# Past keys on VectorE, and the second half of two norms turned behind the next product's first piece

## The chip, the cores and the metric

The kernel runs on the eight cores of one Trainium2 chip, one program on all of them. Each core computes 64 of the 512 output rows, and no core waits for another. A core has TensorE (PE; its weight loads are shown as PEld), VectorE (DVE), ScalarE (ACT), GpSimd (POOL) and SyncE (SP), which here issues every DMA. The metric is the device time of the slowest core in microseconds.

## The reference

A trunk of two layers on 512 tokens of width 1024. Layer 0 mixes with a gated linear recurrence (HGRN2, 4 heads) beside a Conformer convolution, layer 1 with windowed attention. After the mixer each layer has cross-attention into 256 memory tokens and a SwiGLU block, each behind an RMSNorm and with a plain residual:

```python
def rmsnorm(x, g):
    y = x32 * lax.rsqrt(jnp.mean(x32 * x32, axis=-1, keepdims=True) + EPS)
    return (y * g.astype(jnp.float32)).astype(x.dtype)
...
    state = jnp.exp(b_last[:, :, 0, :, None]) * state + jnp.einsum(
        'bhsk,bhsv->bhkv', k_c * jnp.exp(b_last - b_c), v_c)
...
for l in range(DEPTH):
    ...
    x = x + mix
    x = x + memory_cross_attention(rmsnorm(x, norm_xattn[l]), memn, ...)
    x = x + swiglu_ffn(rmsnorm(x, norm_ffn[l]), ffn_w_in[l], ffn_w_out[l])
return rmsnorm(x, norm_final)
```

## The kernel before

A core takes the 512 tokens that end with its own 64. For layer 0 these are four groups of 128 tokens; the last (`OWN` = 3) is computed in full, the three before it only for what the recurrence needs.

**Products and the weight stream.** The weights come as one stream of 128 units, nearly all of 1 MB, each 4 tiles of 128x512 (`w_raw`, `w_extra`, `w_pairs`: different slots, one kind of data). Up to the end of layer 0 a product (`gemm`) is made of three: ScalarE writes the high part `w_hi` of a unit (L414), VectorE the rest `w_lo` (L420), and TensorE multiplies hi by hi, hi by lo and lo by hi (L581 to L583), 12 matmuls of 512 columns to a unit of four tiles, reading the activations as `a_hi` and `a_lo`. `w_hi` and `w_lo` have a ring of 4 units: a unit can be split when TensorE is through with the unit 4 places before it. Layer 1 multiplies in float32 without splitting (`direct`, L600, L603).

**Queues.** Each engine works through its own list in the order in which the code calls it; semaphores tie them together. SyncE issues the units in order, each when its slot is free: in layer 0 a slot is free when VectorE has split the unit that was in it. The fourth pair of units of the SwiGLU (`FI0_3`) goes to slots that held `XO01`, and is thus issued once VectorE has split `XO01`, the last weights ahead of norm 2. In layer 1 a slot is free when TensorE has used it.

**The recurrence.** ScalarE writes decays `exp(...)` into `scratch` (L1153). GpSimd multiplies the keys of three past groups by them (L1895), and then makes the arguments of seven levels of the recurrence (L1889), the first three at once. VectorE meanwhile works through a convolution of 31 taps, four instructions of 128x128 each (L1514), then writes `m_lo` (L1467, the normed memory read from PSUM), and splits `K00`. TensorE's state products (L750) wait for three past keys and for four pairs of `m_lo`.

**The output product and its inputs.** `EO0` and `EO1` are the halves of layer 0's output product. Their input is the mix, transposed by TensorE into `aux_ps` in two halves; ScalarE copies a half to `a_hi` (L1054), VectorE subtracts to get `a_lo` (L1603). ScalarE also copies the memory's values out of PSUM (`mem_value`, to `mem_v`).

**The norms.** Norm 1 stands between `EO0`, `EO1` and the query product `XQ00`, `XQ01`; norm 2 between `XO00`, `XO01` and `FI0_0`, `FI0_1`. For each half, VectorE adds the product to `x` (`residual`, L1618), TensorE transposes four tiles (`norm_turn`, L536), VectorE multiplies by the norm's weights into `gained` (`norm_gain`, L1627), ScalarE copies that to `a_hi`, and VectorE makes `a_lo` (L1634). The row's scale is applied behind the product. The next product is done in four pieces of one unit each: first half of the input for both outputs, then second half for both. TensorE's list is: `EO1` first unit, turn half 0, `EO1` second unit, turn half 1, then the four pieces.

## Time and profile before

| | us |
|---|---|
| median of the two timed runs | 517.34 (516.67 and 518.0) |
| the profiled execution | 519.11 |
| its span, core 4 (the slowest) | 517.6 |
| spans of the other cores | 508.8 to 517.0; core 6: 514.1 |
| PE busy in the span of core 4 | 460.8 (89%) |
| DVE, ACT, POOL busy | 278.9, 230.1, 39.8 |
| HBM read | 139.30 MB |

The table is of one execution; the time of the profiled execution is 1.5 us longer than the longest span. Matmuls overlap, so that a row's duration is longer than the distance to the next. Brackets at a row's end give how long the engine had been idle and who released it. A row with xN stands for N instructions in succession.

### The profile page before, as it was taken

The numbers are of one execution on the slowest core, as the hardware profiler recorded it, in microseconds if no ns is written. First come the engines' busy times: TensorE is split into PE (matmuls) and PEld (weight loads), VectorE is DVE, ScalarE is ACT, GpSimd is POOL, SyncE is SP. The second block draws the span as 40 slices with busy tenths as digits, with TensorE's granted clock in tenths as the row PEclk, the third lists the DMA queues.
The fourth block names the chain that finished last, engine by engine and source line by source line (L and its number), as shares of the span: only waits on it lengthen the run. The fifth ranks groups of instructions, "written<-read, shape, count | busy, mean of one in ns | idle before, by whom it ended". The sixth has DMA issues, their size and how long they took to land.

```text
span 517.6 us, 7675 instructions; the slowest of 8 cores (508.8 to 517.6 us)
## 1 busy us (share of the span) xinstructions
PE 460.8 (89%) x2651; PEld 347.8 (67%) x2651; DVE 278.9 (54%) x385; ACT 230.1 (44%) x306; POOL 39.8 (8%) x29
## 2 busy tenths in 40 slices
PE   0999999949996799979899999998999999999972
PEld 0877777849995578858688888644559646666641
DVE  2546999987985866377999979104110010110001
ACT  3679777545434756557868765104101010211100
POOL 0000004862210000000000000100000000000000
PEclk9999999979999989989999999999999997999998
DMA  7997884454642899289999999999999995999991
GB/s 210 294 315 300 263 240 139 86 177 138 217 146 98 298 322 339 99 255 324 339 339 344 343 286 329 336 345 345 341 347 342 320 317 184 318 335 342 341 333 40
DMA packets 21829, 140.05 MB, mean 271 GB/s; under 512 B 2464, under 2 KB 3360, under 8 KB 6048
## 3 DMA queue, kind: packets, MB, share of 16 engines
q1 hardware_dynamic: 21792, 139.57, 82.4%
q8 instruction: 22, 0.36, 0.3%
q14 instruction: 15, 0.12, 0.1%
HBM read 139.30 MB, written 0.26 MB: 270 GB/s over the span
## 4 chain that ended last, share of the span: by engine, by line
PE 68%; issue 9%; DVE 9%; DMA 7%; ACT 5%; POOL 1%; DVEq 0%; POOLq 0%; ACTq 0%; SPq 0%
PE gemm_ps L600 13%; PE gemm_ps L581 11%; PE gemm_ps L583 10%; PE gemm_ps L582 10%; PE gemm_ps L603 6%; DMA w_pairs<-in_stream 6%; DVE w_lo L420 4%; PE aux_ps L536 3%; PE gemm_ps L618 3%; ACT w_hi L414 1%; PE aux_ps L885 1%; PE aux_ps L734 1%; DMA xt_raw<-in_x_feat 1%; PE gemm_ps L576 1%; PE gemm_ps L577 1%
## 5 line engine op out<-in xcount | busy, mean ns | idle before, releaser
L420 DVE TENSOR_TENSOR w_lo<-w_raw,w_hi 128x2048 fp32r<-128x2048 f32 (+1 forms) x42 | 90.8, 2172 | 12.7 <-ACT w_hi L414 12.4
L414 ACT ACTIVATE w_hi<-w_raw 128x2048 fp32r<-128x2048 f32 (+1 forms) x42 | 74.1, 1787 | 6.4 <-PE gemm_ps L583 4.5
L420 DVE TENSOR_TENSOR w_lo<-w_extra,w_hi 128x2048 fp32r<-128x2048 f32 x26 | 59.3, 2286 | 7.8 <-ACT w_hi L414 7.0
L581 PE MATMUL gemm_ps<-w_hi,a_hi 128*128 128x512 f32 x136 | 55.9, 411 | 5.1 <-DVE a_lo L1603 4.3
L581 PE MATMUL gemm_ps<-w_hi,xt_hi 128*128 128x512 f32 x112 | 46.2, 412 | 14.8 <-DVE w_lo L420 14.6
L582 PE MATMUL gemm_ps<-w_lo,a_hi 128*128 128x512 f32 x136 | 54.0, 397 | 0.0
L583 PE MATMUL gemm_ps<-w_hi,a_lo 128*128 128x512 f32 x136 | 53.9, 396 | 0.0
L414 ACT ACTIVATE w_hi<-w_extra 128x2048 fp32r<-128x2048 f32 x26 | 49.7, 1910 | 4.9 <-PE gemm_ps L583 4.9
L1870 POOL TENSOR_TENSOR stat<-stat,minus_half 128x1 f32<-128x1 f32 (+2 forms) x11 | 11.2, 1016 | 452.8 <-DVE stat L1666 177.0
L600 PE MATMUL gemm_ps<-w_pairs,a_full 128*64 128x256 f32 x368 | 44.8, 397 | 0.1
L583 PE MATMUL gemm_ps<-w_hi,xt_lo 128*128 128x512 f32 x112 | 44.7, 399 | 0.0
L582 PE MATMUL gemm_ps<-w_lo,xt_hi 128*128 128x512 f32 x112 | 44.6, 398 | 0.0
L600 PEld LDWEIGHTS gemm_ps<-w_pairs,a_full 128*64 128x64 f32 x368 | 26.8, 143 | 14.5 <-issue 3.4
L581 PEld LDWEIGHTS gemm_ps<-w_hi,xt_hi 128*128 128x128 f32 x112 | 21.7, 194 | 21.1 <-issue 16.8
L1514 DVE SCALAR_TENSOR_TENSOR arena<-arena,vec 128x128 f32<-128x128 f32 x120 | 35.7, 371 | 0.0
L581 PEld LDWEIGHTS gemm_ps<-w_hi,a_hi 128*128 128x128 f32 x136 | 26.3, 193 | 11.6 <-issue 6.5
L583 PEld LDWEIGHTS gemm_ps<-w_hi,a_lo 128*128 128x128 f32 x136 | 26.1, 192 | 5.8
L582 PEld LDWEIGHTS gemm_ps<-w_lo,a_hi 128*128 128x128 f32 x136 | 26.3, 193 | 5.0
L1054 ACT ACTIVATE arena<-aux_ps 128x512 f32<-128x512 f32 (+1 forms) x17 | 8.4, 508 | 40.1 <-PE aux_ps L536 33.8
L536 PEld LDWEIGHTS aux_ps<-ident,arena 128*128 128x128 f32 x103 | 12.4, 140 | 19.7 <-issue 17.7
L536 PE MATMUL aux_ps<-ident,arena 128*128 128x128 f32 x103 | 19.2, 282 | 6.8 <-DVE arena L1763 2.3
L582 PEld LDWEIGHTS gemm_ps<-w_lo,xt_hi 128*128 128x128 f32 x112 | 21.7, 194 | 4.8 <-issue 0.5
(224 smaller groups left out, 753.1 us busy)
## 6 DMA issues: line engine op xcount, KB each, us to landing
w_raw<-in_stream SPq DMA_DIRECT2D x52, 1024.0 KB, 10.7
w_extra<-in_stream SPq DMA_DIRECT2D x38, 1024.0 KB, 11.6
w_pairs<-in_stream SPq DMA_DIRECT2D x30, 1024.0 KB, 22.2
w_raw<-in_stream SPq DMA_DIRECT2D x6, 512.0 KB, 10.1
xt_raw<-in_x_feat SPq DMA_DIRECT2D x4, 512.0 KB, 9.7
arena<-in_x_tok SPq DMA_DIRECT2D x2, 1024.0 KB, 17.3
mem_tok<-in_mem SPq DMA_DIRECT2D x1, 1024.0 KB, 9.7
w_pairs<-in_stream SPq DMA_DIRECT2D x2, 512.0 KB, 26.3
```

What stands on the lines that cost most here:

```text
L414: nc.scalar.activation(w_hi[:, pair, 0:kt], home(u)[:, 0:kt], ACT.Copy).then_inc(w_hi_ready, 1)
L420: nc.vector.tensor_tensor(w_lo[:, pair, 0:kt], home(u)[:, 0:kt], w_hi[:, pair, 0:kt].bitcast(F32), ALU.subtract).then_inc(w_lo_ready, 1)
L536: return nc.tensor.transpose(o, i_, ident[:, :] if idn is None else idn)
L581: nc.tensor.matmul(o, hi(k), w_hi[:, slot, n], start=first, stop=False)
L582: nc.tensor.matmul(o, hi(k), w_lo[:, slot, n], start=False, stop=False)
L583: mm = nc.tensor.matmul(o, lo(k), w_hi[:, slot, n], start=False, stop=last)
L600: mm = nc.tensor.matmul(bank[CHUNK * b:CHUNK * b + CHUNK, 0:256], src(k), w[:, folded(b)], start=first, stop=last)
L603: mm = nc.tensor.matmul(bank[:, :], src(k), w, start=first, stop=last)
L618: mm = nc.tensor.matmul(bank[:, c * P + b * CHUNK:c * P + b * CHUNK + CHUNK], w[:, 2 * b + d, c * P:c * P + P], y_qt[:, t:t + CHUNK], star ...
L1054: return nc.scalar.activation(o, i_, ACT.Copy, **kw)
L1514: ins = stt(conv_y[:, c], u, w, conv_y[:, c], ALU.mult, ALU.add)
L1870: tt(dst, src, minus_half[:, 0:n], ALU.pow).then_inc(s(signal), 1)
```

## The change

Three past keys go from GpSimd to VectorE, one behind the conv's taps 6 to 8 and two behind taps 9 to 12. In both norms, TensorE transposes the second half after the next product's first piece. `norm_gain` and `gained` are gone: ScalarE and VectorE read the transposes in PSUM and apply the norm's weights (one column of `vec` per tile of 128) themselves, in four instructions of 128x128 each. At `EO0`, ScalarE copies the first half of `a_hi` before it splits `EO0`'s second unit and before it copies the memory's values.

```diff
--- before.py
+++ after.py
@@ -359,7 +359,7 @@
         f_silu, f_act = carve(late, 2, 256), carve(late + 512, 2, 256)
         silu1, act1 = carve(late, 2, P), carve(late + 256, 2, P)
         x_fold = carve(late + 512, N)
-        gained, squares = carve(late, 2, N), carve(late + 1024, N)
+        squares = carve(late + 1024, N)
         fold_own, fold_sum = lev_mask[:, 0], lev_mask[:, 1]
         x_q, x_qt, x_p, x_pt = (carve(1024 * n, 1024) for n in range(4))
         s_kv, s_kt, s_q = carve(0, N), carve(512, 2, P), carve(768, N)
@@ -822,6 +822,8 @@
                 for u in range(2):
                     for n in range(2):
                         gemm(f"XQ0{n}", 0, own, halves("a_ready", 0) if n == 0 else None, units=(u,))
+                        if u == n == 0:
+                            norm_turn(1, 1)
                 for half in range(2):
                     wait_taken(pe, f"XQ0{half}")
                     for c in range(4):
@@ -865,7 +867,6 @@
                 gemm("XO01", 0, own, units=(0,))
                 norm_turn(2, 0)
                 gemm("XO01", 0, own, units=(1,))
-                norm_turn(2, 1)
 
             def cross_attention_1():
                 direct("XQ10", 0, own_rows, halves("a_ready", 6))
@@ -933,6 +934,8 @@
                 for u in range(2):
                     for n in range(2):
                         gemm(f"FI0_{n}", 0, own, halves("a_ready", 2) if n == 0 else None, units=(u,))
+                        if u == n == 0:
+                            norm_turn(2, 1)
                 turn(0)
                 for n in range(2, FI):
                     gemm(f"FI0_{n}", 0, own)
@@ -1032,7 +1035,6 @@
             gemm("EO1", 0, own, units=(0,))
             norm_turn(1, 0)
             gemm("EO1", 0, own, units=(1,))
-            norm_turn(1, 1)
             cross_attention_0()
             ffn_0()
             window_attention()
@@ -1224,12 +1226,12 @@
             act.wait_ge(s("ln_squared"), 1)
             act.wait_ge(s("conv_normed"), 1)
             nc.scalar.activation(scratch[:, 3], conv_mix, ACT.Tanh).then_inc(s("conv_tanh"), 1)
-            mem_value(0, 0)
-            hi_through("EO0", 1)
             for half in range(2):
                 act.wait_ge(s("mix_ps"), half + 1)
                 copy(a_hi[:, 4 * half:4 * half + 4], by_head(aux_ps[half][:, :])).then_inc(s("mix_hi"), 1)
                 if half == 0:
+                    hi_through("EO0", 1)
+                    mem_value(0, 0)
                     mem_value(0, 1)
 
             def square(n, half):
@@ -1243,8 +1245,11 @@
 
             def norm_hi(n, half):
 
-                act.wait_ge(s("gained"), 2 * (n - 1) + half + 1)
-                copy(a_hi[:, 4 * half:4 * half + 4], by_tile(gained[:, half], P)).then_inc(s("a_hi_ready"), 1)
+                act.wait_ge(s("x_turned"), 2 * (n - 1) + half + 1)
+                for c in range(4):
+                    ins = copy(a_hi[:, 4 * half + c], aux_ps[half][:, c * P:(c + 1) * P],
+                               scale=column(NORM_GAIN[n] + 4 * half + c))
+                ins.then_inc(s("a_hi_ready"), 1)
 
             def query(half):
                 copy(x_q[:, half * N:half * N + N], wait_done(act, f"XQ0{half}")[:, :]).then_inc(taken_by["a"], 1)
@@ -1373,8 +1378,8 @@
             hi_through("XQ00", 0)
             norm_hi(1, 0)
             hi_through("XQ01", 0)
+            hi_through("XQ00", 1)
             square(1, 0)
-            hi_through("XQ00", 1)
             norm_hi(1, 1)
             hi_through("XQ01", 1)
             square(1, 1)
@@ -1397,8 +1402,8 @@
             hi_through("FI0_0", 0)
             norm_hi(2, 0)
             hi_through("FI0_1", 0)
+            hi_through("FI0_0", 1)
             square(2, 0)
-            hi_through("FI0_0", 1)
             norm_hi(2, 1)
             hi_through("FI0_1", 1)
             square(2, 1)
@@ -1521,7 +1526,17 @@
             dve.wait_ge(s("mem_squared"), MT)
             ts(mem_ms, mem_ss, 1.0 / D, EPS, ALU.mult, ALU.add).then_inc(s("mem_ms"), 1)
             lo_through("g")
-            conv_taps(6, 20)
+            def past_key(g):
+                dve.wait_ge(s("decay_exp"), g + 1)
+                dve.wait_ge(s("key_ready"), 1)
+                tt(key[:, g], key[:, g], scratch[:, g], ALU.mult).then_inc(s("past_keys"), 1)
+
+            conv_taps(6, 9)
+            past_key(0)
+            conv_taps(9, 13)
+            past_key(1)
+            past_key(2)
+            conv_taps(13, 20)
             dve.wait_ge(s("qe_exp"), 1)
             dve.wait_ge(s("qt_ready"), 1)
             tt(qe_t, qe_t, q_t, ALU.mult).then_inc(s("qe_ready"), 1)
@@ -1621,18 +1636,14 @@
                 own = x_fold[:, folded(half)]
                 tt(own, wait_done(dve, f"{name}{half}")[:, 0:256], own, ALU.add).then_inc(taken_by["v"], 1)
 
-            def norm_gain(n, half):
-
-                dve.wait_ge(s("x_turned"), 2 * (n - 1) + half + 1)
-                tt(by_tile(gained[:, half], P), by_tile(aux_ps[half][:, :], P),
-                   tile_columns(NORM_GAIN[n] + 4 * half, 4, P), ALU.mult).then_inc(s("gained"), 1)
-
             def norm_lo(n, half):
 
                 dve.wait_ge(s("a_hi_ready"), 2 * (n - 1) + half + 1)
-                k = slice(4 * half, 4 * half + 4)
-                tt(a_lo[:, k], by_tile(gained[:, half], P), a_hi[:, k].bitcast(F32),
-                   ALU.subtract).then_inc(s("a_ready"), 1)
+                for c in range(4):
+                    k = 4 * half + c
+                    ins = stt(a_lo[:, k], aux_ps[half][:, c * P:(c + 1) * P], column(NORM_GAIN[n] + k),
+                              a_hi[:, k].bitcast(F32), ALU.mult, ALU.subtract)
+                ins.then_inc(s("a_ready"), 1)
 
             def norm_full(half):
 
@@ -1819,14 +1830,12 @@
             lo_through("EO1", 1)
             dve.wait_ge(s("x_landed"), 16)
             residual("EO", 0)
-            norm_gain(1, 0)
             lo_through("XQ00", 0)
             norm_lo(1, 0)
+            residual("EO", 1)
             lo_through("XQ01", 0)
-            residual("EO", 1)
-            norm_gain(1, 1)
+            lo_through("XQ00", 1)
             norm_lo(1, 1)
-            lo_through("XQ00", 1)
             lo_through("XQ01", 1)
             norm_scale(1)
             lo_through("V01", 0)
@@ -1839,14 +1848,12 @@
             lo_through("XO01", 0)
             lo_through("XO01", 1)
             residual("XO0", 0)
-            norm_gain(2, 0)
             lo_through("FI0_0", 0)
             norm_lo(2, 0)
+            residual("XO0", 1)
             lo_through("FI0_1", 0)
-            residual("XO0", 1)
-            norm_gain(2, 1)
+            lo_through("FI0_0", 1)
             norm_lo(2, 1)
-            lo_through("FI0_0", 1)
             lo_through("FI0_1", 1)
             norm_scale(2)
             ffn_0()
@@ -1888,11 +1895,6 @@
                 mid = b[:, :, size - 1:size].to_broadcast([P, HEADS * P // (2 * size), 2 * size])
                 tt(e, b, mid, ALU.subtract).then_inc(s("lev_arg"), 1)
 
-            for g in range(OWN):
-
-                pool.wait_ge(s("decay_exp"), g + 1)
-                pool.wait_ge(s("key_ready"), 1)
-                tt(key[:, g], key[:, g], scratch[:, g], ALU.mult).then_inc(s("past_keys"), 1)
             pool.wait_ge(s("past_keys"), OWN)
             pool.wait_ge(s("bt_ready"), 1)
             level(0)
```

VectorE between the taps and the splits of `K00`, before (`arena<-arena,vec` are conv taps, `m_lo` the memory's low part):

```order
L420 TENSOR_TENSOR w_lo<-w_raw,w_hi 128x2048 x2
L1514 SCALAR_TENSOR_TENSOR arena<-arena,vec 128x128 x56
L1527 TENSOR_TENSOR arena<-arena 128x512
L1467 SCALAR_TENSOR_TENSOR m_lo<-aux_ps,vec,m_hi 128x256 x4
L420 TENSOR_TENSOR w_lo<-w_raw,w_hi 128x2048 x2
L1546 TENSOR_TENSOR arena<-aux_ps,ident 128x512
L1467 SCALAR_TENSOR_TENSOR m_lo<-aux_ps,vec,m_hi 128x256 x4
```

and now:

```order
L420 TENSOR_TENSOR w_lo<-w_raw,w_hi 128x2048 x2
L1519 SCALAR_TENSOR_TENSOR arena<-arena,vec 128x128 x12
L1532 TENSOR_TENSOR arena<-arena,scratch 128x512
L1519 SCALAR_TENSOR_TENSOR arena<-arena,vec 128x128 x16
L1532 TENSOR_TENSOR arena<-arena,scratch 128x512 x2
L1519 SCALAR_TENSOR_TENSOR arena<-arena,vec 128x128 x28
L1542 TENSOR_TENSOR arena<-arena 128x512
L1472 SCALAR_TENSOR_TENSOR m_lo<-aux_ps,vec,m_hi 128x256 x4
L420 TENSOR_TENSOR w_lo<-w_raw,w_hi 128x2048 x2
L1561 TENSOR_TENSOR arena<-aux_ps,ident 128x512
L1472 SCALAR_TENSOR_TENSOR m_lo<-aux_ps,vec,m_hi 128x256 x4
```

The taps stand in three groups, with one past key (`arena<-arena,scratch`) behind the first and two behind the second.

VectorE in norm 1, from the last split of `EO1`, before (L1618 is the residual, L1627 `norm_gain`, L1634 `norm_lo`, `w_lo` the splits of `XQ00` and `XQ01`):

```order
L420 TENSOR_TENSOR w_lo<-w_raw,w_hi 128x2048
L1618 TENSOR_TENSOR x<-gemm_ps,x 128x512
L1627 TENSOR_TENSOR arena<-aux_ps,vec 128x512
L420 TENSOR_TENSOR w_lo<-w_raw,w_hi 128x2048
L1634 TENSOR_TENSOR a_lo<-arena,a_hi 128x512
L420 TENSOR_TENSOR w_lo<-w_raw,w_hi 128x2048
L1618 TENSOR_TENSOR x<-gemm_ps,x 128x512
L1627 TENSOR_TENSOR arena<-aux_ps,vec 128x512
L1634 TENSOR_TENSOR a_lo<-arena,a_hi 128x512
L420 TENSOR_TENSOR w_lo<-w_raw,w_hi 128x2048
L420 TENSOR_TENSOR w_lo<-w_extra_56,w_hi 128x2048
```

and now (L1633 the residual, L1644 `norm_lo`):

```order
L420 TENSOR_TENSOR w_lo<-w_raw,w_hi 128x2048
L1633 TENSOR_TENSOR x<-gemm_ps,x 128x512
L420 TENSOR_TENSOR w_lo<-w_raw,w_hi 128x2048
L1644 SCALAR_TENSOR_TENSOR a_lo<-aux_ps,vec,a_hi 128x128 x4
L1633 TENSOR_TENSOR x<-gemm_ps,x 128x512
L420 TENSOR_TENSOR w_lo<-w_raw,w_hi 128x2048 x2
L1644 SCALAR_TENSOR_TENSOR a_lo<-aux_ps,vec,a_hi 128x128 x4
L420 TENSOR_TENSOR w_lo<-w_extra_56,w_hi 128x2048
```

The residual of the second half stands one split earlier, both `norm_gain` are gone, each `norm_lo` is four instructions, and two splits stand between residual and the second `norm_lo`. Norm 2 is moved in the same way.

ScalarE from the tanh of the conv's mix on, before (`a_hi<-aux_ps` are the halves of the mix, `mem_v` the memory's values, `a_hi<-arena` norm 1's first half):

```order
L1226 ACTIVATE scratch<-arena 128x512
L1054 ACTIVATE mem_v_46<-gemm_ps 128x512
L414 ACTIVATE w_hi<-w_extra_56 128x2048
L1054 ACTIVATE a_hi<-aux_ps 128x512
L1054 ACTIVATE mem_v_46<-gemm_ps 128x512
L1054 ACTIVATE a_hi<-aux_ps 128x512
L414 ACTIVATE w_hi<-w_extra_57 128x2048
L414 ACTIVATE w_hi<-w_raw 128x2048 x2
L1054 ACTIVATE a_hi<-arena 128x512
L414 ACTIVATE w_hi<-w_raw 128x2048
L1242 ACTIVATE arena,stat<-x 128x512
L414 ACTIVATE w_hi<-w_raw 128x2048
```

and now:

```order
L1228 ACTIVATE scratch<-arena 128x512
L1056 ACTIVATE a_hi<-aux_ps 128x512
L414 ACTIVATE w_hi<-w_extra_56 128x2048
L1056 ACTIVATE mem_v_46<-gemm_ps 128x512 x2
L1056 ACTIVATE a_hi<-aux_ps 128x512
L414 ACTIVATE w_hi<-w_extra_57 128x2048
L414 ACTIVATE w_hi<-w_raw 128x2048 x2
L1056 ACTIVATE a_hi<-aux_ps,vec 128x128 x4
L414 ACTIVATE w_hi<-w_raw 128x2048 x2
L1244 ACTIVATE arena,stat<-x 128x512
L1056 ACTIVATE a_hi<-aux_ps,vec 128x128 x4
```

The first copy of `a_hi` stands ahead of `mem_v` and of a split, both copies of `mem_v` behind that split; in norm 1, two splits stand in a row ahead of the square of `x`, which `arena,stat<-x` is.

## Rows read from the trace of the kernel before

**Rows 1.** The page's forty slices of 12.9 us: busy tenths of PE and of the DMA engines.

```profile
PE   0999999949996799979899999998999999999972
DMA  7997884454642899289999999999999995999991
```

**Rows 2.** Timeline of PE: start us, us, engine line op, [idle before <-releaser].

```profile
112.10 1.19 PE L750 MATMUL aux_ps<-arena 128*128 128x128 f32 x4 [6.63 <-DVE m_lo L1467]
163.18 0.47 PE L581 MATMUL gemm_ps<-w_hi,a_hi 128*128 128x512 f32 x1 [2.69 <-DVE a_lo L1603]
181.93 0.78 PE L536 MATMUL aux_ps<-ident,x 128*128 128x128 f32 x4 [4.10 <-DVE x L1618]
230.67 1.09 PE L536 MATMUL aux_ps<-ident,x 128*128 128x128 f32 x4 [3.78 <-DVE x L1618]
```

**Rows 3.** Timeline of ACT at `EO0`, same columns.

```profile
158.84 0.63 ACT L1226 ACTIVATE scratch<-arena 128x512 f32<-128x512 f32 x1 [3.95 <-DVE arena L1598]
159.38 0.58 ACT L1054 ACTIVATE mem_v<-gemm_ps 128x512 f32<-128x512 f32 x1
159.85 1.90 ACT L414 ACTIVATE w_hi<-w_extra 128x2048 fp32r<-128x2048 f32 x1
161.65 0.59 ACT L1054 ACTIVATE a_hi<-aux_ps 128x512 fp32r<-128x512 f32 x1
```

**Rows 4.** Timeline of DVE in norm 1 (three rows) and norm 2.

```profile
173.63 0.68 DVE L1618 TENSOR_TENSOR x<-gemm_ps,x 128x512 f32<-128x512 f32 x1
175.80 2.28 DVE L420 TENSOR_TENSOR w_lo<-w_raw,w_hi 128x2048 fp32r<-128x2048 f32 x1
181.10 0.68 DVE L1618 TENSOR_TENSOR x<-gemm_ps,x 128x512 f32<-128x512 f32 x1
229.84 0.68 DVE L1618 TENSOR_TENSOR x<-gemm_ps,x 128x512 f32<-128x512 f32 x1
```

**Rows 5.** Chain of waits in norm 1: start us, us, what.

```profile
183.14 0.43 PE gemm_ps L582
186.22 0.23 PE gemm_ps L581
```

**Rows 6.** Timeline of ACT: a 128x128 read of PSUM.

```profile
148.67 0.28 ACT L1219 ACTIVATE arena<-aux_ps 128x128 f32<-128x128 f32 x1 [1.40 <-PE aux_ps L777]
```

**Rows 7.** Line L1514 (conv taps): duration ns min/median/max, first and last start.

```profile
L1514 DVE SCALAR_TENSOR_TENSOR arena<-arena,vec x56: 334/340/1394, 85.7 to 101.2; 128x128 f32<-128x128 f32 x56
```

**Rows 8.** Timeline of DVE, taps to `K00`.

```profile
85.73 15.85 DVE L1514 SCALAR_TENSOR_TENSOR arena<-arena,vec 128x128 f32<-128x128 f32 x56
102.11 1.65 DVE L1467 SCALAR_TENSOR_TENSOR m_lo<-aux_ps,vec,m_hi 128x256 fp32r<-128x256 f32 x4
103.68 6.12 DVE L420 TENSOR_TENSOR w_lo<-w_raw,w_hi 128x2048 fp32r<-128x2048 f32 x2
110.31 1.64 DVE L1467 SCALAR_TENSOR_TENSOR m_lo<-aux_ps,vec,m_hi 128x256 fp32r<-128x256 f32 x4
```

**Rows 9.** Timeline of POOL (GpSimd) in the same stretch.

```profile
86.36 1.41 POOL L1895 TENSOR_TENSOR arena<-arena,scratch 128x512 f32<-128x512 f32 x1
91.92 11.42 POOL L1895 TENSOR_TENSOR arena<-arena,scratch 128x512 f32<-128x512 f32 x1 [4.15 <-ACT scratch L1153]
104.79 6.95 POOL L1889 TENSOR_TENSOR scratch<-arena 128x512 f32<-128x512 f32 x3 [0.20 <-POOL arena L1895]
```

**Rows 10.** Windows, 425 to 450 us, cores 4 and 6.

```profile
core 4: us, PE busy (x) PEld busy (x) DVE busy (x) ACT busy (x) POOL busy (x), PEclk, DMA share, GB/s
425.00:450.00 25.00, 23.67 (x175) 16.46 (x177) 2.65 (x8) 3.97 (x10) 0.54 (x1) 0.86 0.74 239
...
core 6: us, PE busy (x) PEld busy (x) DVE busy (x) ACT busy (x) POOL busy (x), PEclk, DMA share, GB/s
425.00:450.00 25.00, 23.26 (x198) 15.48 (x197) 3.25 (x8) 3.97 (x10) 0.54 (x1) 1.00 0.89 287
```

**Rows 11.** Chain of waits at the end.

```profile
476.36 30.21 DMA w_pairs<-in_stream
```

## The prediction

> **What bounds the kernel now.** I read the page's forty slices first, then the timelines of TensorE and of its two suppliers, then the DMA. All times are of core 4, the slowest.
>
> TensorE is busy in nine tenths of most slices; in the stages that the change touches, it waits. Four places carry the argument [rows 2]. At 112.10 it has idled 6.63 us for VectorE's `m_lo`, before the state products. At 163.18 it has idled 2.69 us for `a_lo`, before the first output piece `EO0`. At 181.93 it has idled 4.10 us for VectorE's residual `x`, before the transposes of norm 1's second half, and at 230.67 it has idled 3.78 us for the same thing in norm 2. After the two longest of these, matmuls first go at the lower of the clock's levels (1.2 GHz): a 512-column one took 0.43 us at 183.14 and 0.23 us at 186.22 [rows 5].
>
> The second bound is the weight stream. The DMA row has a 2 in slice 16 (207 to 220 us), 9 from then on, one 5 in slice 33 (427 to 440 us), and 9 again almost to the end [rows 1]. The chain of waits ends in 30.21 us of one transfer [rows 11]. So from about 220 us the end is the restart of the stream, plus the stream, plus what it idles around 433 us. That idle time is 0.26 x 25 = 6.5 us on core 4 and 0.11 x 25 = 2.8 us on core 6 [rows 10]. The restart hangs on the splitting of `XO01`, which lies ahead of norm 2. So what is won before 220 us moves stream and TensorE together; what norm 2 wins moves TensorE alone, and is worth at the end only as much as the idle around 433 us.
>
> **Past keys on VectorE.** GpSimd's three products leave [rows 9]; VectorE gets three `tensor_tensor` of 128x512 between conv taps. One such took 0.68 us [rows 4], so +2.0 us ahead of `m_lo`, for which TensorE idles at 112.10. Given back: one tap took 1394 ns where the median is 340 [rows 7], in the stretch where GpSimd's first key got through in 1.41 us [rows 9]: -1.05. No wait is added: the second key's decay was ready at 91.9 (GpSimd started then, released by ScalarE), and VectorE comes to it after 28 taps at 15.85/56 = 0.28 us and one key, at 85.7 + 7.9 + 0.7 = 94.3 [rows 8]. The two splits of `K00` took 6.12 us [rows 8] where one alone takes 2.28 [rows 4]: 1.6 us go to GpSimd. GpSimd's `level` products still come; they can start at about 96 us, but a GpSimd product that started at 91.92 among the taps ended only 11.42 us later [rows 9], so I let them pass where `m_lo` reads PSUM and at the splits, as now. I take **+1.0**. Bounds: -0.6 if the splits get their 1.6 us back, +2.5 if all three levels (1.05 each) block taps as well. TensorE is busy from 112.10 on, so it all passes on.
>
> The Trainium skill bears on this (page "SBUF — State Buffer", section "SBUF: two separate sides"): VectorE with two SBUF inputs and GpSimd contend for one port pair, an exclusive lock, and whichever starts first holds it for its whole instruction. Taken as it stands, GpSimd would get in after one tap; the row at 91.92 shows it shut out through dozens, so here the measurement decides. It is a rival below.
>
> **ScalarE at `EO0`.** Now the copy of `a_hi` starts at 161.65, behind the `mem_v` copy (159.38) and the split (159.85) [rows 3]. Its row shows no idle time before it, so its input was there already, and it moves ahead of both, to 159.38: -2.27. `a_lo` and `EO0` follow in a chain of fixed pieces, and TensorE's idle 2.69 us is larger than that. The split of `EO0`'s second unit now starts at 159.9, the same as before, so it is no later. The displaced `mem_v` copy is next wanted when `XQ00` opens its bank near 175: free. **-2.3**; bounds 0 and -2.7.
>
> **Norm 1.** Removed: two `norm_gain` on VectorE; four copies and four `a_lo` pieces of 128x128 take the place of one of each per half. On ScalarE a 128x128 PSUM read is 0.28 us [rows 6], so 4 x 0.28 = 1.1 against 0.60 for the 512 columns at 161.65 [rows 3]. On VectorE a tap of that size goes every 0.28 us [rows 8], so 1.1 against 0.68. The walk, in the times of before: `EO1` ends at 181.93 - 4.10 = 177.83. VectorE is through with residual 0 at 174.3 [rows 4], splits `XQ00`'s first unit (2.2) by 176.5, writes four `a_lo` by 177.6: the first piece starts at once, at 177.9, and 12 x 0.227 later is at 180.6. The residual, which was queued behind a split until 181.10 [rows 4], now goes at 178.0; the transposes follow the piece, to 181.1, with no wait. The split of `XQ01`'s first unit ends at 181.0: TensorE 181.1 to 183.9. ScalarE's four copies end at 182.2; VectorE, after the next split (183.2), writes `a_lo` by 184.3: TensorE waits 0.5, then 184.4 to 187.1. The last split ends at 186.5, before it is wanted; the last piece ends at 189.9. Before, 48 matmuls from 182.7 with some eight at 0.43 ended at 182.7 + 48 x 0.227 + 8 x 0.2 = 195.2. **-5.2**; half of it is the idle and transposes, and 1.6 the low clock. Bounds -3 and -6.
>
> **Norm 2** is the same turn. Idle 3.78 us, the transposes at 1.09 us, some five slow matmuls; against that the same wait of 0.5 and a wait of 0.6 for `f_act`, since ScalarE's table load and silu now come while VectorE is splitting. **-4.6** for TensorE; bounds -3 and -5.5.
>
> **Sum.** TensorE on core 4: +1.0 - 2.3 - 5.2 - 4.6 = -11.1. The restart of the stream: -6.5. Core 4 has 6.5 us of idle to swallow norm 2's 4.6, so it ends at 517.6 - 11.1 = 506.5. Core 6 ends at 514.1 - 6.5 - 2.8 = 504.8, so core 4 stays the slowest. The profiled execution, 519.11 us, would be 508.0; the median of the two timed runs, 517.34, lies 1.8 below it, so 506.2. In such a run the slowest core may have idle time nearer to core 6's, which gives -9.3 and 508.0. Between the two I put **507.0 us**, right on the 2% line (0.98 x 517.34 = 507.0). About 2% is what a measurement of this kernel can tell from no change.
>
> **Rivals.**
> - *The stream keeps norm 2's gain.* For it: the 9s from slice 17 on, and core 6's 2.8 us. Against: core 4's and the end's idle. Gain 6.5 to 9.3: 508.0 to 510.8. Chance 0.30.
> - *The port comes free.* With the keys gone, the levels pass in the 1.65 us in which `m_lo` reads PSUM, and the splits go at 2.28: 1.6 less, 505.4. For it: the 6.12 us. Against: three levels of over 1 us don't fit. Chance 0.12.
> - *GpSimd gets in after one tap,* and the levels block taps for 3 x 1.05 us while the splits get 1.6 back: +1.5, 508.5. For it: the one tap of 1394 ns. Against: 11.42 us. Chance 0.07. This is what the lock rule of the page "SBUF — State Buffer" gives.
> - *Small pieces are dear.* If 128x128 costs what 128x512 does (0.60, 0.68), the second half's `a_hi` and `a_lo` come about 3 us later in each norm: 511 to 513. Against: the rows of 0.28. Chance 0.08.
> - *Slower: the low clock.* TensorE works in `XQ0` and `FI0` with several short waits in place of one long wait each. If that keeps the clock at 1.2 GHz, each of the 96 matmuls costs 0.2 us more. It decides from about 52 of them (10.3 us) on: 517.5, and 526 with all. Against: the long wait before 181.93 cost some eight slow matmuls only, and the new waits are shorter. Chance 0.03.
>
> **Chances.** The forecast has 0.40. Below 507.0 lie half of it, the free port, and a part of the stream's case: faster by over 2% 0.45; within 2% 0.52; slower 0.03. Range 503.5 to 511.5: from the free port with the bounds of norm 1 and `EO0` together, up to the stream keeping everything, with the dear pieces' upper half left out.
>
> **What would show it.** At the state products, TensorE's wait about 7.6 us, and three 0.68 us products among VectorE's taps. At `EO0`, a wait under 1 us. In both norms no wait for `x` at the transposes, one wait of about 0.5 us for `a_lo`, and a full granted clock. From 425 to 450 us a DMA share of 0.9 or more on all cores, and more TensorE waits for `w_pairs` at the end. I am wrong if `a_lo` comes over 2 us after the first piece's end, if the `K00` splits change by more than 1 us, or if the DMA idles as before around 433 us.

## The result, and the profile after

The median of the changed kernel's 11 executions was 524.0 us (506.47 to 540.88), that of 10 executions of the kernel before beside them 525.8 us (516.45 to 552.71). In eight of the eleven, and in five of the ten, some cores had a lower granted clock for part of the span (in the rows below 0.92 against 0.98 over the span, and some 17 us more), so the medians say little, and what follows compares the executions and cores without it. The ratio of those executions is 0.9802, with an interval of 0.9774 to 0.9830: a gain of 10.2 us is clear, on which side of 2% it lies is not. Applied to the 517.34 us of before this is 507.1 us, and the changed kernel's three took 506.47, 507.54 and 508.88. The forecast was 507.0, but it was a forecast of the median, and 524.0 lies outside its range of 503.5 to 511.5.

Spans and mean granted clock of the profiled execution, taken with these times:

```profile
core 1: 504.6 us, clock 0.979
...
core 4: 521.0 us, clock 0.921
...
core 6: 503.9 us, clock 0.975
```

Rows of the changed kernel are from core 1 where no other core is named. Where two kernels are compared by their spans, it is the mean over all cores of all executions whose mean granted clock was 0.96 or more (cores at full clock, below), with the standard error of that mean (cores of one execution are not quite independent, so it is somewhat too small).

The timeline of TensorE, every place that answers to one of [rows 2] (columns as there), and the last transposes ahead of the second halves of `XQ0` and of the feed-forward's first activations:

```profile
113.04 3.32 PE L750 MATMUL aux_ps<-arena 128*128 128x128 f32 x14 [6.93 <-DVE m_lo L1472]
161.94 0.47 PE L581 MATMUL gemm_ps<-w_hi,a_hi 128*128 128x512 f32 x1 [0.41 <-DVE a_lo L1618]
167.00 0.47 PE L581 MATMUL gemm_ps<-w_hi,a_hi 128*128 128x512 f32 x1 [1.64 <-DVE a_lo L1618]
179.40 0.60 PE L536 MATMUL aux_ps<-ident,x 128*128 128x128 f32 x4
182.96 0.47 PE L581 MATMUL gemm_ps<-w_hi,a_hi 128*128 128x512 f32 x1 [0.19 <-DVE a_lo L1644]
189.52 0.63 PE L536 MATMUL aux_ps<-ident,arena 128*128 128x128 f32 x4 [0.40 <-ACT arena L1056]
226.95 0.47 PE L581 MATMUL gemm_ps<-w_hi,a_hi 128*128 128x512 f32 x1 [0.27 <-DVE a_lo L1644]
233.31 0.41 PE L536 MATMUL aux_ps<-ident,arena 128*128 128x128 f32 x2 [0.67 <-DVE arena L1726]
246.59 0.41 PE L536 MATMUL aux_ps<-ident,arena 128*128 128x128 f32 x2 [1.32 <-DVE arena L1726]
```

The same later places in the kernel before, core 4:

```profile
168.25 0.47 PE L581 MATMUL gemm_ps<-w_hi,a_hi 128*128 128x512 f32 x1 [1.63 <-DVE a_lo L1603]
195.90 0.63 PE L536 MATMUL aux_ps<-ident,arena 128*128 128x128 f32 x4 [0.40 <-ACT arena L1054]
257.06 0.41 PE L536 MATMUL aux_ps<-ident,arena 128*128 128x128 f32 x2 [1.35 <-DVE arena L1715]
```

Read as distances between rows, core 4 before against core 1 now, these price the steps. From the state products to `EO0`: 163.18 - 112.10 = 51.08 before [rows 2], 161.94 - 113.04 = 48.90 now, **-2.2**. The wait of 2.69 us is 0.41; the one at the second half, 1.63, is as it was. From `EO0` to the second transposes behind `XQ0`: 195.90 - 163.18 = 32.72, now 189.52 - 161.94 = 27.58, **-5.1**. The transposes of `x` at 179.40 wait for nothing, and the matmuls behind them follow each other at 0.23 us, none at 0.43. From there to 257.06: 61.16, now 246.59 - 189.52 = 57.07, **-4.1**. Ahead of the state products the wait is 6.93 us, against 6.63 on core 4 [rows 2].

Core 4 is the mild case of before at `EO0`. Windows (columns as in [rows 10]) from the first matmul of `EO0` to the one at its second half, core 1 and then core 4, both of before:

```profile
162.40:169.10 6.70, 5.03 (x16) 3.84 (x17) 3.41 (x3) 1.51 (x2) 0.00 (x0) 0.75 0.27 88
```

```profile
163.10:168.20 5.10, 3.44 (x16) 2.67 (x16) 3.42 (x3) 1.48 (x2) 0.00 (x0) 1.00 0.00 0
```

The granted clock is 0.75 on core 1 and 1.00 on core 4, for the same twelve matmuls and the same wait: behind the wait of 2.69 us TensorE fell to the lower of its two levels on five of the eight cores of before, and the stretch took 6.7 us there instead of 5.1. In the seven traces of kernels with this wait it did so on 26 of 56 cores; in the eight traces with the wait of 0.41 us, on none of 64. Taken as the mean of eight cores, TensorE reaches its first product of layer 1 12.0 us earlier than before, counted from VectorE's first tap of [rows 8] (233.1 us, in a second trace of the changed kernel, against 245.1).

VectorE and GpSimd from the conv taps to the second `m_lo`, the rows that answer to [rows 8] and [rows 9]:

```profile
86.37 3.23 DVE L1519 SCALAR_TENSOR_TENSOR arena<-arena,vec 128x128 f32<-128x128 f32 x12
89.52 0.67 DVE L1532 TENSOR_TENSOR arena<-arena,scratch 128x512 f32<-128x512 f32 x1
90.13 4.28 DVE L1519 SCALAR_TENSOR_TENSOR arena<-arena,vec 128x128 f32<-128x128 f32 x16
94.33 1.27 DVE L1532 TENSOR_TENSOR arena<-arena,scratch 128x512 f32<-128x512 f32 x2
95.53 7.43 DVE L1519 SCALAR_TENSOR_TENSOR arena<-arena,vec 128x128 f32<-128x128 f32 x28
...
105.06 5.67 DVE L420 TENSOR_TENSOR w_lo<-w_raw,w_hi 128x2048 fp32r<-128x2048 f32 x2
...
95.81 12.77 POOL L1896 TENSOR_TENSOR scratch<-arena 128x512 f32<-128x512 f32 x3 [8.81 <-DVE arena L1532]
```

The keys cost 0.67 + 1.27 = 1.9 us, and the 56 taps now take 3.23 + 4.28 + 7.43 = 14.94 us. GpSimd's three `level` products are stuck among the taps. That is so on four of the eight cores; on the other four they get in at once, as on core 4:

```profile
95.11 3.38 POOL L1896 TENSOR_TENSOR scratch<-arena 128x512 f32<-128x512 f32 x3 [8.81 <-DVE arena L1532]
94.82 9.86 DVE L1519 SCALAR_TENSOR_TENSOR arena<-arena,vec 128x128 f32<-128x128 f32 x28
106.77 4.48 DVE L420 TENSOR_TENSOR w_lo<-w_raw,w_hi 128x2048 fp32r<-128x2048 f32 x2
106.22 0.63 PE L536 MATMUL aux_ps<-ident,mem_tok 128*128 128x128 f32 x4 [1.69 <-DVE m_lo L1472]
113.57 4.26 PE L750 MATMUL aux_ps<-arena 128*128 128x128 f32 x24 [5.94 <-DVE m_lo L1472]
```

Now 28 taps take 9.86 us and not 7.43, so each product cost VectorE 0.8 us; the two splits then go free of GpSimd in 4.48 us. From the first tap to the state products it is 27.9 us on such a core and 26.7 on one like core 1. And the same stretch in the kernel before on core 1, not core 4:

```profile
86.44 14.79 DVE L1514 SCALAR_TENSOR_TENSOR arena<-arena,vec 128x128 f32<-128x128 f32 x56
...
103.32 6.35 DVE L420 TENSOR_TENSOR w_lo<-w_raw,w_hi 128x2048 fp32r<-128x2048 f32 x2
...
87.05 20.47 POOL L1895 TENSOR_TENSOR arena<-arena,scratch 128x512 f32<-128x512 f32 x3
...
111.98 2.26 PE L750 MATMUL aux_ps<-arena 128*128 128x128 f32 x9 [5.80 <-DVE m_lo L1467]
```

Here GpSimd's first key did not get through early either (20.47 us for three), so no tap was blocked: 14.79 us for 56, where core 4 shows 15.85 [rows 8]. TensorE's wait was 5.80 us. Six of the eight cores were like this one (25.5 us from the first tap to the state products), two like core 4 (26.4).

The weight stream, windows of core 1, against [rows 10]:

```profile
core 1: us, PE busy (x) PEld busy (x) DVE busy (x) ACT busy (x) POOL busy (x), PEclk, DMA share, GB/s
400.00:425.00 25.00, 23.95 (x118) 14.54 (x114) 3.38 (x9) 2.31 (x7) 0.00 (x0) 0.86 0.92 310
425.00:450.00 25.00, 24.31 (x208) 14.82 (x206) 3.19 (x9) 4.58 (x14) 0.54 (x1) 1.00 1.00 325
```

and the last transfer in the chain of waits, against [rows 11]:

```profile
464.14 29.78 DMA w_pairs<-in_stream
```

The DMA engines hardly idle where they idled before: 1.00 on 425 to 450 us against 0.74 and 0.89. Over 400 to 450 what is left is 0.08 x 25 = 2 us. It is 0.99 to 1.00 on all four cores at full clock and 0.58 to 0.68 on the other four; in a second trace, with all eight at full clock, 0.98 to 1.00. In the trace of before all DMA engines stood still together on six of the eight cores, for 0.4 to 4.7 us, ahead of one unit of weights, `FI1_5`'s second; it waits for the slot that the first unit of `XO10` leaves, so for TensorE's own progress.

### The profile page after: what moved, and what is told of

Same layout as the page of the kernel before. It is cut to its first block, busy times and chain, and to the rows that moved or that the text cites. A ratio compares the mean times of both kernels' runs of the same rounds, so it can differ in the third digit from the quotient of the medians.

```text
span 521.0 us, 7685 instructions; the slowest of 8 cores (501.9 to 521.0 us)
## 1 busy us (share of the span) xinstructions
PE 476.5 (91%) x2651; PEld 362.9 (70%) x2651; DVE 280.5 (54%) x396; ACT 232.0 (45%) x318; POOL 22.2 (4%) x26
## 4 chain that ended last, share of the span: by engine, by line
PE 69%; DVE 11%; issue 7%; DMA 7%; ACT 4%; DVEq 0%; POOLq 0%; ACTq 0%; SPq 0%
PE gemm_ps L600 13%; PE gemm_ps L581 12%; PE gemm_ps L582 11%; PE gemm_ps L583 11%; PE gemm_ps L603 6%; DMA w_pairs<-in_stream 5%; PE aux_ps L536 3%; DVE arena L1519 3%; DVE w_lo L420 3%; PE gemm_ps L618 3%; PE aux_ps L886 1%; PE aux_ps L734 1%; PE gemm_ps L577 1%; PE gemm_ps L576 1%; PE gemm_ps L578 1%
## 5 line engine op out<-in xcount | busy, mean ns | idle before, releaser
L420 DVE TENSOR_TENSOR w_lo<-w_raw,w_hi 128x2048 fp32r<-128x2048 f32 (+1 forms) x42 | 89.2, 2135 | 14.3 <-ACT w_hi L414 14.2
L420 DVE TENSOR_TENSOR w_lo<-w_extra,w_hi 128x2048 fp32r<-128x2048 f32 x26 | 59.3, 2288 | 11.2 <-ACT w_hi L414 10.3
L581 PE MATMUL gemm_ps<-w_hi,a_hi 128*128 128x512 f32 x136 | 60.1, 442 | 2.5 <-DVE a_lo L1618 2.0
L583 PE MATMUL gemm_ps<-w_hi,a_lo 128*128 128x512 f32 x136 | 58.5, 430 | 0.0
L582 PE MATMUL gemm_ps<-w_lo,a_hi 128*128 128x512 f32 x136 | 58.5, 430 | 0.0
L1519 DVE SCALAR_TENSOR_TENSOR arena<-arena,vec 128x128 f32<-128x128 f32 x120 | 37.2, 386 | 0.0
L581 PEld LDWEIGHTS gemm_ps<-w_hi,a_hi 128*128 128x128 f32 x136 | 29.5, 217 | 8.8 <-issue 3.4
L583 PEld LDWEIGHTS gemm_ps<-w_hi,a_lo 128*128 128x128 f32 x136 | 29.5, 217 | 6.0
L582 PEld LDWEIGHTS gemm_ps<-w_lo,a_hi 128*128 128x128 f32 x136 | 29.5, 217 | 5.2
## 6 DMA issues: line engine op xcount, KB each, us to landing
w_raw<-in_stream SPq DMA_DIRECT2D x52, 1024.0 KB, 10.4
```

Source lines behind the costliest of these rows:

```text
L420: nc.vector.tensor_tensor(w_lo[:, pair, 0:kt], home(u)[:, 0:kt], w_hi[:, pair, 0:kt].bitcast(F32), ALU.subtract).then_inc(w_lo_ready, 1)
L581: nc.tensor.matmul(o, hi(k), w_hi[:, slot, n], start=first, stop=False)
L582: nc.tensor.matmul(o, hi(k), w_lo[:, slot, n], start=False, stop=False)
L583: mm = nc.tensor.matmul(o, lo(k), w_hi[:, slot, n], start=False, stop=last)
L1519: ins = stt(conv_y[:, c], u, w, conv_y[:, c], ALU.mult, ALU.add)
```

## Experiments

**The past keys alone on VectorE.** The kernel before with

```diff
-conv_taps(6, 20)
+conv_taps(6, 9); past_key(0); conv_taps(9, 13); past_key(1); past_key(2); conv_taps(13, 20)
```

and GpSimd's loop removed.

> Before, with only the three past keys moved to VectorE. My theory (DVE pays for the keys ahead of m_lo, the rest of the kernel is carried along): TensorE's wait before the state products grows from 5.8-6.6 to about 6.9 us, the K00 splits stay near 6 us, and the kernel is slower by about 1 us: ratio 1.002, between 1.000 and 1.004. Rival (the SBUF port comes free): the splits go at 2.28 us each, the wait shrinks, ratio 0.997 to 0.999.

Ratio 1.0014 (0.9983 to 1.0045); mean span 516.7 +- 0.2 against 515.6 +- 0.3, so +1.1 us. The ratio alone can't tell that from nothing. Its trace shows both ways that GpSimd can go. Timeline of core 0, then of core 1:

```profile
95.55 12.76 POOL L1899 TENSOR_TENSOR scratch<-arena 128x512 f32<-128x512 f32 x3 [8.81 <-DVE arena L1527]
112.78 5.07 PE L750 MATMUL aux_ps<-arena 128*128 128x128 f32 x24 [6.93 <-DVE m_lo L1467]
```

```profile
96.73 3.39 POOL L1899 TENSOR_TENSOR scratch<-arena 128x512 f32<-128x512 f32 x3 [8.80 <-DVE arena L1527]
115.19 3.11 PE L750 MATMUL aux_ps<-arena 128*128 128x128 f32 x13 [5.94 <-DVE m_lo L1467]
```

On core 0 the three `level` products are stuck among the taps. On core 1 they get through, and the splits of `K00` take 4.47 us. That is the rival in which GpSimd gets in early, in its mechanism: here on two cores of eight, in the changed kernel's own trace on four of eight, in its second trace on one.

**The keys back on GpSimd** in the changed kernel, the reverse edit. Run twice, on two chips; the second time beside the changed kernel.

> The changed kernel with the three past keys put back on GpSimd. My theory: the wait before the state products is 5.8 us again, and the kernel gains about 1 us more than the change: ratio to before 0.978 (change 0.980). Rival (moving the keys was worth something): ratio 0.982 or more.

> The changed kernel with the three multiplications of the past keys back on GpSimd, beside the changed kernel on one chip. Theory (keys on VectorE cost 1.1 us, and time gained ahead of the restart of the weight stream passes to the end): 0.978, 1.1 us under the changed kernel. Rival (the end hangs on the stream alone): equal to the changed kernel within 0.5 us.

> The changed kernel once more, to stand on one chip beside the two below. Every theory: 0.980 of the kernel before (0.977 to 0.983); mean span of its cores at full clock some 10.5 us under the kernel before's.

The first run: mean 506.4 +- 0.4 against 515.6 for the kernel before, -9.2, and the wait 5.8 us again on seven of eight cores. That is a ratio of 0.982, not the 0.978 expected, and the number that was named for the rival; the changed kernel was not run on this chip, so this run doesn't price the keys. The second, on one chip: kernel before 513.4 +- 0.3, changed kernel 503.6 +- 0.3 (ratio 0.9837, 0.9692 to 0.9982), keys back 501.8 +- 0.3. So at the end the keys on VectorE cost 1.8 +- 0.4 us; by the wait 1.1, and by TensorE's arrival at layer 1 also 1.1. By these means the rival in which the keys make no difference falls.

**ScalarE's order at `EO0` alone.** The kernel before with

```diff
-mem_value(0, 0)
-hi_through("EO0", 1)
 for half in range(2):
     ...
     if half == 0:
+        hi_through("EO0", 1)
+        mem_value(0, 0)
```

> The kernel before with the reordered ScalarE work at EO0 alone. Theory: 1.6 to 2.4 us of TensorE's wait go and pass to the end as norm 1's do, ratio 0.995 to 0.997. Rival: the wait only moves to the second half, and the ratio is 0.999 to 1.001.

There is no ratio of executions here. The mean of 12 cores is 510.4 +- 0.5 against 513.4 +- 0.3: -3.0 +- 0.6. The timeline of TensorE on core 6:

```profile
159.21 0.47 PE L581 MATMUL gemm_ps<-w_hi,a_hi 128*128 128x512 f32 x1 [0.41 <-DVE a_lo L1603]
164.26 0.47 PE L581 MATMUL gemm_ps<-w_hi,a_hi 128*128 128x512 f32 x1 [1.63 <-DVE a_lo L1603]
```

2.69 became 0.41, and the wait at the second half did not grow. It did not just move. If anything the end gained more than these 2.3 us, and the lower clock behind the long wait is a likely reason: in this trace the first half of `EO0` took 5.1 us on all eight cores. A second pair says the same: both norms' turns together (below) and the changed kernel with the keys back differ in this order alone, and the mean spans on one chip are 505.7 +- 0.3 and 501.8 +- 0.3, -3.9, or -3.5 when each is taken against the kernel before beside it.

**Norm 1's turn alone.** The kernel before with `norm_turn(1, 1)` behind the first piece of `XQ00`, the weights applied where PSUM is read for n = 1, the residual of the second half ahead of the split of `XQ01`, and the splits moved as in the change:

```diff
 gemm(f"XQ0{n}", 0, own, ..., units=(u,))
+if u == n == 0:
+    norm_turn(1, 1)
```

> Before, with only norm 1 turned behind XQ00's first piece and read from PSUM by ScalarE and VectorE. It lies ahead of the restart of the weight stream near 220 us, so my theory says that all of its 5 to 6 us reach the end: ratio 0.989 (0.987 to 0.991). Rival (it is swallowed like norm 2 by the stream): ratio 0.993 to 0.996.

Ratio 0.9905 (0.9876 to 0.9934), mean span 511.5 +- 0.3 against 515.6: -4.1. Most of the 5.1 us that TensorE gains reaches the end, not all of it as expected.

**Norm 2's turn alone,** the same edit for `FI0_0` and n = 2. Run twice, on two chips.

> Before, with only norm 2 turned behind FI0_0's first piece. It lies behind the restart of the weight stream. My theory: TensorE reaches layer 1 about 4 us earlier, the issue of unit FI0_3 does not move, and the end moves only by what the DMA engines idled between 425 and 450 us (2.5 to 3.5 us on cores without a clock drop there): ratio 0.993 to 0.995, DMA share from 420 to 450 us at 0.97 or more. Rival (TensorE alone sets the end): the full 4 us or more, ratio 0.991, and the DMA idles as before.

> The kernel before with norm 2's turn alone, a second time. The first time it gained nothing, on a chip on which a unit of weights landed every 3.14 us behind 320 us against 3.09 us in the kernel before's own trace. Theory (the stream keeps as much of norm 2's gain as its own rate demands): if units land every 3.09 us here, 1 to 3 us are gained, ratio 0.994 to 0.998; if every 3.14 us, nothing. Rival (norm 2's gain is lost inside TensorE's own layer 1): nothing at either rate, 0.999 to 1.001.

The first time nothing: 515.5 +- 0.4 against 515.6, where 2.5 to 3.5 us had been expected. The second time the ratio was 0.9928 (0.9885 to 0.9971), mean span 509.9 +- 0.3 against 513.8 +- 0.2: -3.9, nearly all that TensorE gains and more than the 1 to 3 us expected. In both traces TensorE needs 105.9 us from the issue of the unit at which the stream restarts to the first product of layer 1, against 110.2 before: -4.3. What differs is the stream. The waits of TensorE on core 0 from 310 us on, first of the first run, then of the second:

```profile
PE gemm_ps L600 <- DMA w_pairs<-in_stream: 5.6, 4, 2.0
PE gemm_ps L603 <- DMA w_extra<-in_stream: 1.1, 1, 1.1
```

```profile
PE gemm_ps L600 <- DMA w_pairs<-in_stream: 3.7, 4, 1.6
```

and the windows of core 5 in the same order:

```profile
330.00:410.00 80.00, 73.17 (x510) 46.42 (x506) 12.25 (x32) 12.39 (x38) 2.31 (x3) 1.00 1.00 337
```

```profile
330.00:410.00 80.00, 74.67 (x523) 47.37 (x520) 12.50 (x33) 12.43 (x38) 2.52 (x4) 1.00 1.00 341
```

With the DMA share at 1.00 in both, the first chip moved less. From the landing of `FI0_4`'s second unit to that of `FI1_5`'s first, 61 units later, it is 198.0 us in the first run and 194.0 in the second (mean of eight cores). The other traces divide in the same way, cores at full clock alone: 197.1 to 197.6 us in the three others of that chip, 193.9 to 194.7 in all the rest with full loads. Ahead of 430 us TensorE waits for a landing on six of eight cores in the first run and on none in the second. So the stream loses 4.0 us against the second run, which is what norm 2 gains. I take the rate for the cause; that the two runs were on two chips was not chosen, and the rate was not set by an edit.

**Both norms' turns together,** without keys and `EO0`.

> The kernel before with the turns of norm 1 and norm 2, without the past keys and the order at EO0. Theory: norm 1's 5.1 us pass whole, since they lie ahead of the restart of the stream, and of norm 2's 3.7 as much as alone: ratio 0.984 to 0.988 at 3.09 us a unit, 0.989 to 0.991 at 3.14. Rival (the two gains are independent of the stream): 0.982 to 0.984.

Ratio 0.9843 (0.9803 to 0.9883), mean span 505.7 +- 0.3 against 513.8: -8.1. The parts alone gave 4.1 + 3.9, but the 4.1 is from the chip with the slower stream, so this doesn't show that nothing is lost between them: TensorE reaches layer 1 10.3 us earlier than before here.

**Half the loads at the end.** Both kernels with

```diff
+if u >= 95:
+    sp.dma_start(home(u)[:, 0:2], src[:, 0:2]).then_inc(w_landed[u % LANDINGS], 16)
+    return
```

(half of the weights of most of layer 1's feed-forward are left out). This takes away the stream as a bound.

> The kernel before, with only half of each weight tile group loaded for the units of layer 1's last products (its output is not the reference's). Both theories: the waits of TensorE for weights behind 430 us, 2.6 to 4.9 us in the kernel before, go; expected ratio to the kernel before 0.990 to 0.996. This is the base for the run after_light.

> The changed kernel with the same loads halved. Theory (the weight stream keeps what norm 2 gives): without the stream's bound the end comes earlier by all that TensorE gains, 1.1 lost at the past keys, 2.0 at EO0, 5.4 at norm 1 and 3.8 at norm 2, so 10 us ahead of before_light (ratio 0.970 to 0.975 to the kernel before), where the full stream shows 0.980. Rival (norm 2's gain is lost inside TensorE's own layer 1, by its clock or a VectorE wait): no more than in the full stream, 0.976 or higher when before_light is at 0.996, and the end stays 292 us behind the restart of the stream.

Mean spans 508.4 +- 0.4 and 498.0 +- 0.4, against 513.4 for the full kernel before on that chip. No wait for `w_pairs` is left in either trace, and the difference is 10.4 +- 0.6 us, where 10 was expected. With the full stream it is 9.8 +- 0.4 (one chip) and by the ratio 10.2. The stream bounds the end of both kernels: with half the loads the kernel before gains 5.0 us, the changed one 5.6 (its full-stream mean is from another chip). But of this change it keeps no more than the error of these means, 0.6 +- 0.7 us. The 12.0 us by which TensorE reaches layer 1 earlier are not seen at the end either way. Layer 1 itself took 182.5 +- 0.9 us in the trace of before and 185.5 +- 0.7 in the second trace of the changed kernel; what lengthens it stays open.

**XO01's first unit rounded early,** so that the stream restarts earlier. The changed kernel, and the one with the keys back, with ScalarE's

```diff
+hi_through("XO01", 0)
 ...
-hi_through("XO01", 0)
```

ahead of the copies of the cross-attention's result (the expectation below names the window attention), and VectorE's split likewise ahead of `attended_lo()`.

> The changed kernel, with the first unit of XO01 rounded on ScalarE and VectorE ahead of the copies for the window attention, so that its weight slot comes free some 6 us earlier. Theory (the stream restarts with that slot and bounds the end): 2 to 4 us faster than the changed kernel, ratio to the kernel before 0.973 to 0.977. Rival (the stream waits for other slots just behind it, or TensorE bounds the end): 0.980 as the changed kernel.

> The keys back on GpSimd and XO01's first unit rounded early. Theory (after early_split: the stream restarts early, then waits for the slot of XO10's first unit, so TensorE up to XO10 sets the end): 1 to 2 us under the changed kernel, ratio 0.976 to 0.978. Rival (the restart of the stream sets the end alone): 4 to 6 us under it, ratio 0.969 to 0.973.

SyncE's issues of `FI0_3` on core 1, in the changed kernel (its first unit) and then with the early split (x2: one row from the first unit's issue to the second's end):

```profile
214.10 0.33 SPq L481 DMA_DIRECT2D w_raw<-in_stream  x1
```

```profile
206.76 6.62 SPq L481 DMA_DIRECT2D w_raw<-in_stream  x2
```

Only the first unit goes early, some 6 us; the second one waits for `XO01`'s second split and goes 2.2 us earlier. The mean spans are 502.6 +- 0.7 (513.4 before: -10.8, against -9.8 and -10.2 for the changed kernel) and 500.6 +- 0.3, 1.2 us under its partner without the early split and 3.0 under the changed kernel, halfway between the 1 to 2 us of the theory and the 4 to 6 of its rival; 1.8 of the 3.0 are the keys. The windows of core 1 of the first kernel show where the lead of the stream went:

```profile
400.00:425.00 25.00, 23.95 (x118) 14.23 (x116) 3.00 (x9) 2.08 (x6) 0.00 (x0) 0.86 0.76 245
```

TensorE is busy as in the changed kernel (23.95), and the DMA idles 0.24 x 25 = 6 us instead of 2. All engines of the DMA stand still for 4.5 us ahead of the same unit of `FI1_5`. The two kernels with the keys back, on one chip, say it for all cores at full clock (times from the issue of `FI0_2`): with the early split the unit ahead of that one lands 4.8 us earlier, that unit itself is issued 0.3 us earlier, and the end comes 1.0 us earlier. My theory that the restart of the stream bounds the end fell; TensorE, up to the first unit of `XO10`, sets when the last 23 units of weights can go.

## Why the forecast held, and why it missed

**The step that failed is the last of the sum: "The profiled execution, 519.11 us, would be 508.0; the median of the two timed runs, 517.34, lies 1.8 below it, so 506.2."** It takes the level of 517.34 us, two executions, as the level at which a median of the kernel will lie. With ten executions the kernel before's own median was 525.8, 8.5 us above its first two, and the changed kernel's 524.0 stands 16.5 us above the middle one of its three executions at full clock. The range held the doubt about the costs and none about that level: no case in it was an execution with cores at a lower granted clock. The profile of before had no such core, so its rows could not have sized it; a range around a median of two should have had a case for it.

That the ratio leads to 507.1 where 507.0 was forecast is in part luck. At the end the keys cost 1.8 us and not 1.0, `EO0`'s order gave 3.0 to 3.5 and not 2.3, and norm 1 and norm 2 gave 4.1 and 3.9 where 5.2 and 4.6 were forecast; part of these misses cancel. TensorE's own gain up to layer 1, forecast as 11.1, was 12.0, and some 2 us of it did not reach the end.

**Past keys.** Forecast +1.0 in the wait, measured +1.1 on a core where GpSimd is stuck both times (5.8 us, now 6.9), and +1.8 +- 0.4 at the end. That the size is near comes from two errors that cancel. The -1.05 given back for "one tap took 1394 ns" was core 4's case; on six of eight cores no tap was blocked and nothing came back. In place of it the two `K00` splits gave back 6.35 - 5.67 = 0.7 (I had put this at nothing, and at 1.6 us only in the lower bound). So 1.9 - 0.7 = +1.2. The wait of 7.6 us that I named from core 4's 6.63 is 6.93. "I let them pass where `m_lo` reads PSUM and at the splits" held on four cores of eight and failed on the other four, core 4 among them: there the three products went in among the taps, at 0.8 us each and not 1.05, and the splits got 1.6 us back. That is the rival put at 0.07, and the sign "if the `K00` splits change by more than 1 us" (6.12 to 4.48 us on core 4). From the first tap to the state products core 4 went from 26.4 to 27.9 us: +1.5, inside the bounds of this term. The Trainium skill's page "SBUF — State Buffer", section "SBUF: two separate sides", has the lock go to whichever engine starts first, for its whole instruction. The rows show that, three GpSimd products in 3.38 us with VectorE held up 0.8 us by each, and they show another outcome, three in 12.77 us with VectorE never slowed.

**`EO0`.** Forecast -2.3, measured -2.2 by core 4's rows; the wait is 0.41, under the 1 us that was named. But at the end it was worth 3.0 +- 0.6 us alone. The term had the wait and not what followed it: on five of eight cores of before, not on core 4, TensorE then worked 1.6 us longer at the lower clock.

**Norm 1.** Forecast -5.2, measured -5.1. Four copies of 128x128 were 1.14 us on ScalarE and 1.12 to 1.25 on VectorE, the forecast 1.1 each; the wait was 0.19 instead of 0.5. The dear pieces are out. So is the low clock: all matmuls of `XQ0` took 0.39 to 0.48 us by the row, and none of their starts is 0.43 behind the one before.

Those pieces, ScalarE and then VectorE, in the timeline of core 1:

```profile
180.09 1.15 ACT L1056 ACTIVATE a_hi<-aux_ps,vec 128x128 fp32r<-128x128 f32 x4 [0.82 <-PE aux_ps L536]
181.69 1.12 DVE L1644 SCALAR_TENSOR_TENSOR a_lo<-aux_ps,vec,a_hi 128x128 fp32r<-128x128 f32 x4
```

**Norm 2.** Forecast -4.6 with waits of 0.5 and 0.6; measured -4.1 to 257.06's row and -4.3 to layer 1, with waits of 0.27 and 0.67.

**Restart and end.** Forecast -6.5 for the restart; the rows up to 189.52 give 76.48 - 83.80 = -7.3, and +0.3 in the wait, so -7.0. The idle around 433 us, which was to bound what norm 2 wins, went from 0.26 and 0.11 to 0.00, and there was enough of it. What I had wrong is the reason for that idle. I named the restart as what carries the end; rounding `XO01` early put the stream 4.8 us ahead and got 1. Between the restart and the end stands the slot of `XO10`, which TensorE frees. The rival in which the stream keeps norm 2's gain (0.30) described the slower chip; where norm 2 alone was run again, on another, it fell.

## What to carry to other kernels

Before a term rests on one row of one core, look at the same row on the other cores: the blocked tap stood on two of eight, and the wait of 2.69 us cost a lower clock on five that the core I read didn't show. A load stream that is just in time is bounded by whichever slot it waits for last, not by its first restart; find the unit ahead of which the DMA pauses and ask who frees its slot. And two timed executions are not the distribution: say what the range is of.

## What the runs showed of the hardware

- A GpSimd `tensor_tensor` of 128x512 that meets VectorE's chained 128x128 operations has two outcomes in one kernel: stuck for as long as the chain lasts (three in 12.8 us, VectorE not slowed), or in at once, 1.1 us each, at a cost of 0.8 us to VectorE. Which one it was differed between cores of one execution: over five traces of kernels with the keys on VectorE, it got in at once on 10 of 40 cores.
- Behind a wait of 2.7 us TensorE's granted clock fell to the lower level on 26 of 56 cores, and the stretch of twelve matmuls behind it took 6.7 us instead of 5.1; behind one of 0.4 us at the same place, on none of 64.
- Two chips moved the same 61 units of the weight stream in 198.0 and 194.0 us, with a DMA share of 1.00 from 330 to 410 us on both. A gain of 4 us in TensorE was not seen at the end on the first and was seen nearly whole on the second.
